# Four-pass sums of weight quarters moved from VectorE to GpSimd in a two-group encoder layer

**Profile.** The page is one execution under the profiler, slowest core; times in us unless marked ns, Lnnn a source line. Parts: engine busy times, 40 slices in busy tenths (PEclk is TensorE's granted clock), DMA queues, the critical chain, the costliest instruction groups (busy, mean ns, idle before and its releaser), DMA issues.

```text
span 2224.9 us, 32321 instructions
## 1 busy us (share of the span) xinstructions
PE 2169.3 (98%) x13034; PEld 1947.3 (88%) x13034; DVE 1542.9 (69%) x2217; ACT 1016.4 (46%) x1429; POOL 33.0 (1%) x73
## 2 busy tenths in 40 slices
PE   9999988999999999999999999999999999999998
PEld 5779987887899988789999887899999878999987
DVE  3678966798866648978678487866776437666633
ACT  3455445435424543644465444344554445444422
POOL 0000000000000000000000000000000000000000
PEclk9999999999999999999999999999999999999999
DMA  9856666698698628547766266447765493676642
GB/s 355 322 211 207 246 243 221 234 276 311 251 354 291 224 97 188 188 158 248 271 218 209 97 174 179 143 138 250 249 194 183 142 241 127 224 268 210 223 142 95
DMA packets 209858, 478.45 MB, mean 215 GB/s; under 512 B 78600, under 2 KB 92040, under 8 KB 209325
## 3 DMA queue, kind: packets, MB, share of 16 engines
q1 hardware_dynamic: 188590, 428.81, 57.9%
q10 hardware_dynamic: 21120, 47.58, 5.7%
HBM read 400.84 MB, written 67.63 MB: 211 GB/s over the span
## 4 chain that ended last, share of the span: by engine, by line
PE 79%; DVE 6%; DMA 5%; ACT 2%; SPq 2%; issue 1%; ACTq 0%; DVEq 0%
PE ps L950 78%; DMA raw<-in_w_gu 2%; DVE wlo L1887 2%; SPq L829 1%; DMA raw<-in_w_dn 1%; ACT whi L1357 1%; DVE pr L2119 1%; DMA raw<-w_quarter 0%; DMA raw_more<-w_quarter 0%; DMA raw_more<-in_w_gu 0%; ACT junk L1380 0%; PE ps L980 0%; DMA u<-in_w_ada 0%; DVE s_stage L1881 0%; DVE s_stage L1882 0%
## 5 line engine op out<-in xcount | busy, mean ns | idle before, releaser
L1887 DVE TENSOR_TENSOR wlo<-raw,whi 128x1024 fp32r<-128x1024 f32 x461 | 559.4, 1219 | 323.1 <-ACT whi L1357 322.7
L1357 ACT ACTIVATE whi<-raw 128x1024 fp32r<-128x1024 f32 x461 | 481.8, 1053 | 402.6 <-DMA raw<-w_quarter 111.1
L950 PE MATMUL ps<-c_hi,whi 128*128 128x256 f32 x1544 | 437.5, 283 | 4.9 <-DVE u L1979 3.9
L950 PE MATMUL ps<-c_lo,whi 128*128 128x256 f32 x1544 | 436.9, 283 | 0.0
L950 PE MATMUL ps<-c_hi,wlo 128*128 128x256 f32 x1544 | 436.9, 283 | 0.0
L950 PE MATMUL ps<-h_hi,whi 128*128 128x384 f32 (+2 forms) x1128 | 382.6, 339 | 9.2 <-DVE wlo L1887 5.6
L950 PE MATMUL ps<-h_lo,whi 128*128 128x384 f32 (+2 forms) x1128 | 379.8, 337 | 0.0
L950 PE MATMUL ps<-h_hi,wlo 128*128 128x384 f32 (+2 forms) x1128 | 379.7, 337 | 0.0
L950 PEld LDWEIGHTS ps<-c_hi,whi 128*128 128x128 f32 x1544 | 296.3, 192 | 6.1 <-DVE u L1979 4.5
L950 PEld LDWEIGHTS ps<-c_lo,whi 128*128 128x128 f32 x1544 | 296.4, 192 | 0.2
L950 PEld LDWEIGHTS ps<-c_hi,wlo 128*128 128x128 f32 x1544 | 296.4, 192 | 0.0
(11 more groups left out here) (223 smaller groups left out, 3086.0 us busy)
## 6 DMA issues: line engine op xcount, KB each, us to landing
raw<-w_sums SPq DMA_DIRECT2D x109, 512.0 KB, 3.7
raw<-in_w_mix SPq DMA_DIRECT2D x103, 512.0 KB, 3.9
raw<-in_w_dn SPq DMA_DIRECT2D x91, 512.0 KB, 3.7
raw<-w_quarter SPq DMA_DIRECT2D x84, 512.0 KB, 4.1
raw<-in_w_gu SPq DMA_DIRECT2D x81, 512.0 KB, 4.2
s_stage<-w_quarter SPq DMA_DIRECT2D x11, 2048.0 KB, 8.4
w_sums<-s_stage ACTq DMA_DIRECT2D x11, 2048.0 KB, 8.5
g_mem<-g_out ACTq DMA_DIRECT2D x33, 512.0 KB, 5.3
```

The source lines that it names most:

```text
L950: return nc.tensor.matmul(out, lhsT, rhs, start=start, stop=stop, skip_group_check=True)
L1357: nc.scalar.activation(high_of(n), raw_of(n), ACT.Copy).then_inc(w_hi, 1)
L1887: tt(low_of(n), raw_of(n), high_of(n).bitcast(F32), ALU.subtract).then_inc(w_lo, 1)
```

**Old kernel.**

| What | Value |
|---|---|
| Median of 3 runs | 2226.88 us (2222.97 to 2229.61) |
| The profiled execution's own time | 2227.35 us |
| Its span in the profile | 2224.9 us |
| TensorE busy | 2169.3 us (98%) |
| TensorE weight loads | 1947.3 us (88%) |
| VectorE busy | 1542.9 us (69%), 2217 instructions |
| ScalarE busy | 1016.4 us (46%) |
| GpSimd busy | 33.0 us (1%), 73 instructions |
| Chain that ended last | TensorE 79%, VectorE 6%, DMA 5%, ScalarE 2% |
| The four lines of the sums (L1880 to L1883) | 11 instructions each, from 339.1 to 752.6 us, median 1215 to 1225 ns |
| Loads of quarters, 2 MB each | 11, issued from 272.2 to 724.5 us, 6.4 to 12.6 us to landing |

**Computes.**

```python
h = _rmsnorm(x, g_pre_mix) * (1 + sc1) + sh1
proj = h @ w_in
ya, pool_new = _pool_mixer(xa, pool_past, start, w_pool, s_pool)
yb, conv_new = _conformer_conv(xb, conv_past, w_dw, b_dw, ln_g, ln_b)
yc, sconv_new = _short_conv(xc, sconv_past, w_sc)
mix = jnp.concatenate([ya, yb, yc], axis=-1) @ w_out
x = x + gt1 * _rmsnorm(mix, g_post_mix)
h = _rmsnorm(x, g_pre_ffn) * (1 + sc2) + sh2
f = (jax.nn.silu(h @ w_gate) * (h @ w_up)) @ w_down
x = x + gt2 * _rmsnorm(f, g_post_ffn)
```

**Change tried.** GpSimd makes the eleven sets. Its waits for the four passes, one after the other, are on its own counter of steps. A set has a fixed place between GpSimd's roots in its program; VectorE's sets and the table of their places are gone. Loads and stores of the sets stay at their units.

```diff
-SUMS_AT = {("gu", 0, 16): 0, ("out", 1, 2): 1, ("in", 2, 2): 2, ("in", 2, 11): 3, ("dn", 0, 6): 4, ("dn", 0, 18): 5,
-           ("gu", 1, 3): 6, ("gu", 1, 7): 7, ("gu", 1, 11): 8, ("gu", 1, 15): 9, ("gu", 1, 19): 10}
...
+            def weight_sums(p):
+
+                pool.wait_ge(quarters_landed, 16 * (p + 1))
+                a11, a12, a21, a22 = (s_stage[:, i, :] for i in range(len(SUMS)))
+                pool.wait_ge(pool_step, steps.step(nc.gpsimd.tensor_tensor(a22, a21, a22, ALU.add)))
+                pool.wait_ge(pool_step, steps.step(nc.gpsimd.tensor_tensor(a21, a11, a21, ALU.subtract)))
+                pool.wait_ge(pool_step, steps.step(nc.gpsimd.tensor_tensor(a11, a22, a11, ALU.subtract)))
+                nc.gpsimd.tensor_tensor(a12, a12, a11, ALU.subtract).then_inc(sums_made, 1)
...
             for c in range(NB):
                 mix_rstds("mix", c)
+                if c == SUMMED:
+                    weight_sums(2)
                 x_rstds("F", c)
+                if c == SUMMED:
+                    for p in (3, 4, 5):
+                        weight_sums(p)
                 if c:
                     mix_rstds("ffn", c - 1)
+                if c == SUMMED:
+                    for p in (6, 7, 8):
+                        weight_sums(p)
                 if c + 2 < NB:
                     x_rstds("M", c + 2)
+                for p in {0: (0, 1), SUMMED: (9, 10)}.get(c, ()):
+                    weight_sums(p)
...
-            def weight_sums(p):
-
-                dve.wait_ge(quarters_landed, 16 * (p + 1))
-                a11, a12, a21, a22 = (s_stage[:, i, :] for i in range(len(SUMS)))
-                after(own.step(tt(a22, a21, a22, ALU.add)))
-                after(own.step(tt(a21, a11, a21, ALU.subtract)))
-                after(own.step(tt(a11, a22, a11, ALU.subtract)))
-                tt(a12, a12, a11, ALU.subtract).then_inc(sums_made, 1)
...
-                    if ("out", c, k) in SUMS_AT:
-                        weight_sums(SUMS_AT["out", c, k])
...
-                        if ("in", c + 1, j) in SUMS_AT:
-                            weight_sums(SUMS_AT["in", c + 1, j])
...
-                        if ("dn", c - 1, k) in SUMS_AT:
-                            weight_sums(SUMS_AT["dn", c - 1, k])
...
-                    if ("gu", c, m) in SUMS_AT:
-                        weight_sums(SUMS_AT["gu", c, m])
```

**Effect.** The kernel now needs 1.2% more time.

| What | Before | After |
|---|---|---|
| Median | 2228.23 us (4 runs, 2222.97 to 2229.61) | 2254.05 us (4 runs, 2250.78 to 2255.16) |
| Ratio to before, 95% interval | 1 | 1.0118 (1.0098 to 1.0138) |
| Span of the profiled execution | 2224.9 us | 2253.3 us |
| VectorE busy | 1542.9 us | 1556.0 us |
| GpSimd busy | 33.0 us | 164.8 us |

The account below looks back on a forecast made before the run. TensorE was taken to bound the kernel, though not everywhere between 272 and 752 us. From 2226.9 us, 5 us gained and 6 us of longer TensorE waits gave 2228 us, with 2216 to 2242 in 8 of 10 cases.

Parts of the forecast that it names:

- The mechanism: GpSimd and VectorE share a read path; GpSimd's long passes might shut VectorE out for their length.
- 8 us for a set against 4.9: Per set, VectorE loses 8 us to GpSimd's passes, where making the sums itself took 4.9 us.
- one pass was put at 2.0 us: GpSimd pass over 1024 columns: 1.0 us one way from a fill's time, 2.0 us for two inputs in turn.
- the roots would not queue behind sets: GpSimd's roots, in the same program as the sets, were expected not to queue long; no size given.
- The 1 us expected back at the last set: At the last of the eleven sets, 1 us gained by taking its sums off VectorE.
- the work on VectorE was mostly hidden: Of 54 us of VectorE work removed between 272 and 752 us, most was hidden under TensorE.
- the chain of waits ran through the sets at 339 and 522 us: Only these two sets, each about 4.9 us long, were places where VectorE's sums were worth time.
- the distance of 4 to 30 us: Stores of the sets stay where they were, 4 to 30 us behind the arrival of the quarters.
- In the first stretch I expect 4 us back, since GpSimd is free from 313 us.: Stretch of 330 to 410 us, where TensorE was idle for 10.2 us: 4 us gained.
- TensorE waits some 6 us longer: Stretch of 460 to 575 us, holding three sets: VectorE's greater need makes TensorE wait 6 us more.
- The estimate of 9 us more need on VectorE: Three sets from 460 to 575 us at 3.1 us each: 9 us, all of VectorE's idle time there.
- The strongest way to another side: Engines share the path by turns at no loss, VectorE wins 4.9 us at 339 and 522 us: 2217 us.

Follow-up runs that it names:

- the one with a single column: In the changed kernel, GpSimd subtracts one column in place of each set's four passes and the quarters are stored as loaded; 2216.09 us, ratio to before 0.9959.

**Why the prediction was wrong.**

The prediction said 2228 us, 2216 to 2242, with "within 0.3%" as the likeliest; the kernel takes 2254.05 us, 1.2% more than before.

**The main cause of the outcome.** GpSimd's passes over two tiles in SBUF and VectorE's passes with two inputs there shut each other out, one instruction at a time: a pass of VectorE that met one of GpSimd's took 2.82 to 2.86 us where it takes 0.74 alone. With fills of the same length, which read nothing, in the same places, the kernel took 2213.9 us; with the passes it takes 2254.05. The 40 us between them are the price of the reading. It was paid at few places: with the three sets that run between 460 and 575 us (sets 3, 4 and 5) put back on VectorE the kernel took 2233.9 us, and with the first two (sets 0 and 1) back as well 2225.7, the time of before (2227.25 on that chip).

**What was right.** The mechanism was drawn from a one-column addition that ended only with VectorE's pass beside it (0.92 us for 0.20). Its size was right too: 8 us for a set against 4.9 was the estimate. Measured, set 4 lengthened five taps by 8.4 us (11.72 for 3.31), and set 0 lengthened four low parts and one low part of y by 4.3 + 2.1 + 1.8 = 8.3 us. That the two agree so well is in part luck: one pass was put at 2.0 us, from the time of a fill; alone it takes 2.4, and up to 3.4 with its wait for VectorE, but a VectorE pass that meets one is only some 2.1 us longer. That the roots would not queue behind sets was right: none waited for a set; from the first set on each began when ScalarE's sum of squares was ready. The 1 us expected back at the last set came, with the one before it: from 700 to 800 us TensorE's lag falls from 31.5 to 29.9 us. That the work on VectorE was mostly hidden was right: without any sums the kernel took 2216.1 us, 11 less than before, for 54 us of VectorE's work. But the prediction said that the chain of waits ran through the sets at 339 and 522 us and at no other place. It ran through those at 560 and 748 us too; four sets in the chain are 20 us, and without any sums 11 of them came back (13 with the fills). And the distance of 4 to 30 us that it gave between the arrival of quarters and their store was 15 to 29 us, and 59 for the first set; nothing came of that.

**The step that failed first:** "In the first stretch I expect 4 us back, since GpSimd is free from 313 us." That looked at GpSimd only: the exclusion was charged to the stretch of three sets, and for sets 0 and 1 it was put at nothing. At 316 us, when it began set 0, VectorE made two low parts and then the low part of y for which TensorE waited; in the kernel before, the set came at 339 us, where VectorE had placed it behind that work. TensorE waited 9.5 us for that low part, 2.2 before. It fell back by 9 us at once, took back 6 where the old set was gone, and fell back by 7 more at set 1, which met the chain of short passes behind the normalisation. In place of 4 us back, 11 were lost between 310 and 413 us. Set 1 began as soon as its load had landed, as nine of the eleven sets did. Set 0 did not: its quarters had landed at 287 us, and it began at 316 because its place in GpSimd's program is behind the roots of 315 us. Either way the moment no longer followed VectorE's own order, and the exclusion then put the set before whatever was urgent there.

**The term that was mis-sized:** "TensorE waits some 6 us longer" in the stretch of three sets. It was 18: the stretch took 115 us before and 133 after for the same products. The estimate of 9 us more need on VectorE was itself near (set 4's taps alone: 8.4 - 4.9 = 3.5 us against the 3.1 of the estimate); what failed was where it fell. The term charged VectorE's extra need against its idle time over the whole stretch (9 against 9). But in the kernel before that idle time lay behind 515 us. From 460 us until then VectorE had none, so that every microsecond went into the next thing due. Set 3, at 465 us, made the transposes for SyncE 6.5 us late beside TensorE (473.99 us for 455.13, with TensorE 12.4 us behind), and SyncE issues the weights behind them in order. The last load of the input projection's weights was thus issued 7 us late beside TensorE (497.14 us for 477.75). It took 9 us to land; with the fills the same load took 10.2 us, but was issued in time, and TensorE lost less than 1 us. The late load and set 4's 8.4 us came together before the low part of a down-projection input at 533.5 us, for which TensorE waited. From 520 to 535 us it was busy for 5.6 us, and its granted clock was 0.66, so after these waits part of its products also ran at the lower of the two levels.

**What the range missed.** Gains and losses were expected to offset each other. The strongest way to another side that was named, 2217 us with a path shared at no loss, is near what the two kernels without reading passes show (2213.9 and 2216.1). The way up was not sized: eleven sets at 8 us each are 88 us of waiting, on an engine whose passes TensorE waited for at five of the sets.

**What to carry to other kernels.**

In this kernel, work taken from VectorE and given to GpSimd was gone only where GpSimd's instructions did not read SBUF while VectorE's had two inputs there: 54 us of work left VectorE and 65 us of waiting came. Before such a move, look at which VectorE instructions run at the moments at which GpSimd's will start, and what waits for them; a long instruction on the other side of the shared path goes ahead of the urgent one. Idle time summed over a stretch does not pay for work that arrives in the part of it that has none.

**What the runs showed of the hardware beyond that.**

- A long GpSimd pass does not shut out all of VectorE. The product with one input in PSUM kept 0.41 us beside one, and two transposes of a tile (one input), at 473.99 us beside GpSimd's pass of 473.06 to 476.34, took 2.36 us together as without it. But one operation of a tile with a scalar, 128x384 with one input, took 2.38 us beside a pass where the same operation had taken 0.36. The Trainium skill ("SBUF — State Buffer", section "Who interferes with whom") states that such operations can enter a mode with two ports and then contend; the 2.38 us agree, and no run here shows which mode it was in.
- The turns are not always even. GpSimd's addition of two columns at 196 us took 8.07 us in the changed kernel, until VectorE's unbroken row of passes paused at 203.9, and 0.73 us in the kernel before. It took 8.4 us with the fills, 8.2 and 8.3 us in the two kernels with sets put back, and 1.5 us in the one with a single column, so it hangs on small shifts in time and not on the sets, the first of which starts 110 us later. TensorE fell back by 2 to 4 us there. Why GpSimd gets its turn between VectorE's passes at 522 us and not at 196 is open.
- Alone, a GpSimd pass over two 128x1024 tiles took 2.35 to 2.41 us, VectorE's 1.22. The Trainium skill ("GPSIMD Engine Reference", section "3.1 Elementwise — side-by-side cycle accounting") gives 4497 against 2293 ns for 2,048 columns. Half of these are estimates for 1,024 columns, 2.25 and 1.15 us, and the trace agrees to 7%.
